# A ring of 20 weight slots in place of 16, another order of the experts, and one register load for each

**Profile.** How to read it: one execution, slowest core, us unless ns; L and a number is a source line. 1 busy time by engine, 2 the same in 40 slices (tenths; PEclk the granted TensorE clock), 3 DMA queues, 4 the chain that set the end, 5 groups by cost and what they waited for, 6 DMA issues and landing times.

```text
span 1451.2 us, 26669 instructions
## 1 busy us (share of the span) xinstructions
PE 1163.9 (80%) x10619; PEld 568.0 (39%) x10619; DVE 325.6 (22%) x829; ACT 319.5 (22%) x616; POOL 43.6 (3%) x114
## 2 busy tenths in 40 slices
PE   2999999995797669887788876988778876986666
PEld 1787777863243113343233421333223431331112
DVE  2044357644211011111012111121111211120012
ACT  1118873112112111111111121112111121121111
POOL 4000000030000000000000000000000000000000
PEclk9999999997799779998899997999989999997888
DMA  9744537535289999369997899958999999999991
GB/s 322 279 181 171 197 117 254 195 116 231 117 343 416 416 415 417 126 268 418 417 415 287 335 414 416 417 235 334 415 417 406 405 415 416 416 416 416 416 416 66
DMA packets 95550, 467.58 MB, mean 322 GB/s; under 512 B 8462, under 2 KB 9720, under 8 KB 59560
## 3 DMA queue, kind: packets, MB, share of 16 engines
q1 hardware_dynamic: 93040, 463.50, 79.3%
q10 hardware_dynamic: 2024, 1.72, 0.4%
q0 software_dynamic: 368, 0.57, 0.1%
HBM read 464.71 MB, written 1.05 MB: 321 GB/s over the span
## 4 chain that ended last, share of the span: by engine, by line
PE 53%; SPq 21%; DMA 13%; DVE 8%; issue 4%; ACT 1%; ACTq 0%; POOLq 0%; POOL 0%; DVEq 0%
SPq L397 21%; PE bank L949 17%; DMA ring<-in_w_up_dram 11%; PE y_ps L733 10%; PE bank L974 9%; PE y_ps L813 3%; PE bank L907 2%; PE y_ps L845 2%; PE y_ps L927 2%; DMA b_router_b<-in_b_router_dram 1%; PE bank L963 1%; DVE bd_x L1325 1%; DVE mod_add L1328 1%; DVE bd_x L1321 1%; DVE kz L1341 1%
## 5 line engine op out<-in xcount | busy, mean ns | idle before, releaser
L949 PE MATMUL bank<-ring,bd_a 128*32 128x512 f32 x3392 | 452.9, 660 | 75.9 <-DMA ring<-in_w_up_dram 73.9
L974 PE MATMUL bank<-ring,bd_a 128*32 128x256 f32 x3392 | 209.7, 393 | 47.6 <-DMA ring<-in_w_down_dram 27.9
L949 PEld LDWEIGHTS bank<-ring,bd_a 128*32 128x32 f32 x3392 | 105.1, 116 | 346.8 <-issue 169.9
L974 PEld LDWEIGHTS bank<-ring,bd_a 128*32 128x32 f32 x3392 | 111.8, 112 | 133.0 <-DMA ring<-in_w_down_dram 40.1
L733 PE MATMUL y_ps<-ring 128*128 128x256 f32 x656 | 147.7, 382 | 2.0 <-DMA ring<-in_w_in_dram 1.1
L1321 DVE TENSOR_SCALAR bd_x<-bank 128x256 f32<-128x256 f32 x53 | 22.5, 424 | 559.1 <-PE bank L949 559.1
L733 PEld LDWEIGHTS y_ps<-ring 128*128 128x128 f32 x656 | 123.0, 190 | 26.5 <-issue 9.3
L623 ACT ACTIVATE page_n<-bank 128x256 f32<-128x256 f32 x54 | 20.7, 383 | 295.6 <-PE bank L907 295.6
L1341 DVE COPY kz<-bank 128x256 f32<-128x256 f32 x53 | 22.5, 424 | 276.2 <-PE bank L986 276.2
L631 ACT ACTIVATE pT<-bank 128x256 f32<-128x256 f32 x53 | 20.3, 383 | 267.5 <-PE bank L974 267.5
L927 PE MATMUL y_ps<-pT,kz 32*128 32x256 f32 x848 | 61.3, 402 | 13.4 <-DVE kz L1341 13.4
(11 more groups left out here) (295 smaller groups left out, 896.2 us busy)
## 6 DMA issues: line engine op xcount, KB each, us to landing
ring<-in_w_up_dram SPq DMA_DIRECT2D x256, 1024.0 KB, 19.6
ring<-in_w_down_dram SPq DMA_DIRECT2D x128, 1024.0 KB, 23.1
ring<-in_w_ada_dram SPq DMA_DIRECT2D x12, 2048.0 KB, 9.6
ring<-in_w_in_dram SPq DMA_DIRECT2D x10, 2048.0 KB, 8.8
ring<-in_w_br_attn_dram SPq DMA_DIRECT2D x2, 2048.0 KB, 9.7
ring<-in_w_br_lru_dram SPq DMA_DIRECT2D x2, 2048.0 KB, 11.7
ring<-in_w_mix_out_dram SPq DMA_DIRECT2D x2, 2048.0 KB, 8.6
x_tok<-in_x_dram SPq DMA_DIRECT2D x1, 1024.0 KB, 5.4
```

The costliest lines, as they stand in the source:

```text
L949: ins = pe.matmul(hu[32 * c:32 * c + 32, :], xgT[:, k % 2, k // 2, :], ring[:, at, 512 * c:512 * c + 512], start=False, stop=(k == KT - 1) ...
L974: ins = pe.matmul(dn[32 * r:32 * r + 32, 0:256], actT[:, P * b + 32 * q:P * b + 32 * q + 32], ring[:, at, D * b + 256 * r:D * b + 256 * r ...
```

**Starting point.**

| what | value |
|---|---|
| median of 3 runs | 1462.19 us |
| the profiled execution's own time | 1453.33 us |
| its span in the profile | 1451.2 us |
| TensorE matmul busy | 1163.9 us, 80% |
| VectorE, ScalarE busy | 22%, 22% |
| granted clock, mean | 0.925 |
| read from DRAM | 464.71 MB |
| written to DRAM | 1.05 MB |
| mean rate | 322 GB/s |

**Computes.**

```python
u = rms_norm(x, g_pre_mix) * (1 + scale1) + shift1
y = token_mixer(u, ...)
x = x + gate1 * rms_norm(y, g_post_mix)              # this is x1
u = rms_norm(x, g_pre_moe) * (1 + scale2) + shift2
# for each token the 4 experts with the largest logit, gates by softmax over the 4
for e in range(32):
    hu = u[tokens of e] @ w_up[e] + b_up[e]          # w_up[e]: 1024 x 2048, 8 MiB
    x_glu = minimum(hu[:, 0::2], 7.0)
    x_lin = clip(hu[:, 1::2], -7.0, 7.0)
    act = x_glu * sigmoid(1.702 * x_glu) * (x_lin + 1)
    y[tokens of e] += gate * (act @ w_down[e] + b_down[e])   # w_down[e]: 1024 x 1024, 4 MiB
x = x + gate2 * rms_norm(y, g_post_moe)
```

**Change tried.** The ring grows from 16 to 20 slots. Slots 16 to 19 are memory that the mixer's pages page_q, page_n, x_tok and page_x use before. x1 is written to the output's DRAM before the experts start and read back into a slot that is no longer needed at the end; y_out and gate2_b also lie in such slots. Gate 2's row is kept in mod_mul and spread over the partitions behind the last expert. The ranks' places are (13 (r + 1)) mod 31 + 1. The bias matmuls (b_down times gate, into PSUM) come before the first item in place of behind its expert's last up product. TensorE loads one register for each expert in place of two, ahead of the down product, and waits for the gates' transposed copy inside the items.

```diff
 BAYS = 4
-SLOTS = 16
+SLOTS = 20
 PER = 12
 T_S, T_PT, T_PV, T_RI = 18, 20, 21, 20
-SPREAD = 5
+SPREAD = 13
 LRU_SMALL = -0.85
...
             return ctx.enter_context(nc.semaphore(name))
-        ring = sb("ring", [P, SLOTS, 2048])
+        store = sb("store", [P, SLOTS * 2048 + 3 * KT])
+        ring = store[:, 0:SLOTS * 2048].rearrange("p (s n) -> p s n", s=SLOTS)
         bay = [ring[:, 2 * b:2 * b + 2, :].rearrange("p s n -> p (s n)") for b in range(BAYS)]
         xcT, rT, iT, eT = [ring[:, 8 + j, :].rearrange("p (k t) -> p k t", k=KT) for j in range(4)]
-        x_tok = sb("x_tok", [P, TH, D])
+        x_tok = ring[:, 18, :].rearrange("p (h d) -> p h d", h=TH)
         page_u = ring[:, 12, :]
-        page_q = sb("page_q", [P, 2048])
-        page_x = sb("page_x", [P, KT, 3 + S])
+        page_q = ring[:, 16, :]
+        page_x = store[:, 19 * 2048:].rearrange("p (k t) -> p k t", k=KT)
         page_g = sb("page_g", [P, 2048])
...
         page_a = ring[:, 15, :]
-        page_n = sb("page_n", [P, 2048])
+        page_n = ring[:, 17, :]
         tiles = lambda page: page[:, :].rearrange("p (k t) -> p k t", k=KT)
...
         hT = page_x[:, :, 3:3 + S]
-        y_out, u2 = halves(page_q), halves(page_g)
+        u2 = halves(page_g)
         u2T = tiles(page_u)
         scale2_b, shift2_b = page_a[:, 0:D], page_a[:, D:2 * D]
-        gate1_b, gate2_b = page_n[:, 0:D], page_n[:, D:2 * D]
+        gate1_b = page_n[:, 0:D]
         b_up_raw = page_u[0:E, :]
...
         ones = sb("ones", [P, P])
-        bd_a = sb("bd_a", [P, KT, P])
-        bd_x = sb("bd_x", [P, KT, P])
+        bd = sb("bd", [P, 2, KT, P])
+        bd_a, bd_x = bd[:, 0, :, :], bd[:, 1, :, :]
         vec_rows = page_a[0:C_END, 512:512 + P]
...
         bsel = of_sc(CAP // 2, rows=3 * E, dt=BF16)
-        flat_of = lambda t: t.rearrange("p a b -> p (a b)")
-        xgT_flat = flat_of(bd_a[:, 0:2, :])
+        of_mod = carve(mod_add[:, :, :].rearrange("p a b -> p (a b)"))
+        xgT_flat, actT, glu, lin, sig, act_sb = (of_mod(S) for _ in range(6))
         xgT = xgT_flat.rearrange("p (b j s) -> p b j s", b=2, j=4)
-        actT = flat_of(bd_a[:, 2:4, :])
-        glu = flat_of(bd_x[:, 0:2, :])
-        lin = flat_of(bd_x[:, 2:4, :])
-        sig = mod_add[:, 0, 0:256]
-        act_sb = mod_add[:, 1, 0:256]
-        rows = pT[:, :, :, :].rearrange("p a b c -> p (a b c)")[:, 0:256]
+        of_pT = carve(pT[:, :, :, :].rearrange("p a b c -> p (a b c)"))
+        rows, xg_tok = of_pT(256), of_pT(256)
         ohgT = of_kz(S)
...
         b_up_parts = mod_mul[0:3 * E, 1:3, :].rearrange("p a b -> p (a b)").bitcast(BF16)
-        act_kept = page_q[:, :].rearrange("p (b n) -> p b n", b=8)
-        xg_tok = page_n[:, 0:256]
+        gate2_rows = mod_mul[:, 0, :]
+        act_kept = bd[:, :, :, :].rearrange("p a k n -> p (a k n)").rearrange("p (b n) -> p b n", b=8)
         scrap = halves(page_q)
...
         bank = [y_ps[:, i, :] for i in range(4)]
-        bank += [ctx.enter_context(nc.psum_tensor(f"bank{i}", [P, 512], F32)) for i in range(4, 8)]
+        gate2_ps = ctx.enter_context(nc.psum_tensor("gate2_ps", [P, 2, 512], F32))
+        bank += [gate2_ps[:, i, :] for i in range(2)]
+        bank += [ctx.enter_context(nc.psum_tensor(f"bank{i}", [P, 512], F32)) for i in (6, 7)]
         proj = [bank[j][:, 0:256] for j in range(2)]
...
         out_done = sem("out_done")
+        x1_kept = sem("x1_kept")
+        x1_back = sem("x1_back")
+        y_biased = sem("y_biased")
+        gate2_done = sem("gate2_done")
         x_v = x.rearrange("b (h p) d -> (b p) h d", p=P)
...
             return (PER * p + j) % SLOTS, (PER * p + j) // SLOTS
+        x1_slot, x1_uses = slot_of(E - 2, KT)
+        x1 = ring[:, x1_slot, :].rearrange("p (h d) -> p h d", h=TH)
+        y_slot, y_uses = slot_of(E - 2, KT + 1)
+        y_out = ring[:, y_slot, :].rearrange("p (h d) -> p h d", h=TH)
+        gate2_slot, gate2_uses = slot_of(E - 2, KT + 2)
+        gate2_b = ring[:, gate2_slot, 0:D]
         plan = loads()
...
                 sp.dma_start(dst, src).then_inc(bay_in[n % BAYS], 16)
-            for n in (1, 2, 3, 0):
-                b = n
-                last = max(q for q in range(L_END) if q % BAYS == b)
-                sp.wait_ge(load_used, last + 1)
-                for k in (2 * b, 2 * b + 1):
-                    sp.dma_start(ring[:, k, :], up_v[0, :, k, :]).then_inc(w_slot[k], 16)
             sp.wait_ge(hg_ready, 1)
...
                              down_v[0, :, q, :, :]).then_inc(w_slot[8 + q], 16)
+            for n in range(L_LRU, L_END):
+                sp.wait_ge(load_used, n + 1)
+                for k in (2 * (n % BAYS), 2 * (n % BAYS) + 1):
+                    sp.dma_start(ring[:, k, :], up_v[0, :, k, :]).then_inc(w_slot[k], 16)
+            sp.wait_ge(x1_ready, TH)
+            sp.dma_start(out_v, x_tok[:, :, :]).then_inc(x1_kept, 16)
             sp.wait_ge(tab_ready, 1)
...
                         sp.wait_ge(slot_used[k], used)
+                    elif k == 18:
+                        sp.wait_ge(x1_kept, 16)
+                    elif k == 19:
+                        sp.wait_ge(y_biased, 1)
                     if j < KT:
...
                     sp.dma_start(dst, src).then_inc(w_slot[k], 16)
+            sp.wait_ge(slot_used[x1_slot], x1_uses + 1)
+            sp.dma_start(x1, out_v).then_inc(x1_back, 16)
         @block.gpsimd
...
                 pick_bias(i + 1).then_inc(bsel_ready, 1)
+            g.wait_ge(x1_back, 16)
             for h in range(TH):
                 g.wait_ge(out_scaled, h + 1)
-                g.tensor_tensor(x_tok[:, h, 0:384], x_tok[:, h, 0:384], y_out[:, h, 0:384], ALU.add)\
+                g.tensor_tensor(x1[:, h, 0:384], x1[:, h, 0:384], y_out[:, h, 0:384], ALU.add)\
                  .then_inc(out_ready[h], 1)
...
             a.dma_start(b_down_sb, b_down.rearrange("l e d -> (l e) d")).then_inc(route_in, 16)
-            for n, dst in enumerate((gate1_b, shift2_b, scale2_b, gate2_b)):
+            for n, dst in enumerate((gate1_b, shift2_b, scale2_b)):
                 a.wait_ge(spread_done, n // 2 + 1)
...
                 a.wait_ge(out_ready[h], 2)
-                a.dma_start(out_v[:, h, :], x_tok[:, h, :]).then_inc(out_done, 16)
+                a.dma_start(out_v[:, h, :], x1[:, h, :]).then_inc(out_done, 16)
             a.wait_ge(out_done, 16 * TH)
...
             branch(L_ATTN, attnT, 0)
-            def spread(m):
+            def spread(m, parts):
                 pe.wait_ge(mod_vec, m + 1)
-                for j in range(4):
+                for j in parts:
                     ins = pe.matmul(bank[2 + j][:, :], ones[32 * j:32 * j + 1, :], mod_add[32 * j:32 * j + 1, m, :],
...
             pe.wait_ge(hg_ready, 1)
-            spread(1)
+            spread(1, range(4))
             branch(L_LRU, geluT, KT)
             pe.wait_ge(spread_copied, 4)
-            spread(2)
+            spread(2, range(2))
             pe.wait_ge(merged, KT)
...
                 if h == 1:
-                    pe.wait_ge(spread_copied, 8)
+                    pe.wait_ge(spread_copied, 6)
                 for cc in range(2):
...
                     for r in range(4):
-                        pe.matmul(y_ps[:, r, 256 * h:256 * h + 256], gateT[:, P * h:P * h + P],
+                        ins = pe.matmul(y_ps[:, r, 256 * h:256 * h + 256], gateT[:, P * h:P * h + P],
                                   b_down_sb[:, 256 * r:256 * r + 256], start=(h == 0), stop=False, skip_group_check=True)
+                        if h == TH - 1 and r == 3:
+                            ins.then_inc(y_biased, 1)
             def up(i, p, last):
...
                 ins.then_inc(ohgT_done, 1)
+            def end_of(p):
+                return pe.value_load(tab[0:1, p + 1:p + 2], min_val=1, max_val=ITEMS - 1)
             pe.wait_ge(tab_ready, 1)
-            n_items = pe.value_load(tab[0:1, E:E + 1], min_val=E, max_val=ITEMS - 1)
             gather(0)
+            biases()
             turn_gathered(0)
+            first, end = 0, end_of(0)
             pe.wait_ge(b_up_ready, 1)
             for p in range(E):
-                first, end = items_at(pe, p)
-                if p:
-                    pe.wait_ge(ohgT_ready, first)
                 with pe.If(first + 1 < end):
...
                         up(i, p, False)
+                        if p:
+                            pe.wait_ge(ohgT_ready, first)
                         turn_act(i)
                 up(end - 1, p, True)
-                if p == 0:
-                    biases()
-                else:
+                if p:
                     combine(first - 1)
+                following = end_of(p + 1) if p < E - 1 else None
                 turn_act(end - 1)
...
                 down(end - 1, end, p, True)
-            combine(n_items - 1).then_inc(yacc_done, 1)
+                first, end = end, following
+            combine(first - 1).then_inc(yacc_done, 1)
+            for j in (2, 3):
```

(16 more changed lines are left out.)

**Predicted.** The prediction took the weight stream to bound the expert stage. Its terms, -40 (slots), -4 (spacing), -9 (last place), -1 (register load) and +2 us (gate 2), sum to -52 us: 1410 us, between 1393 and 1430.

**After the run.** Change in run time: -4.0%.

| what | before | after |
|---|---|---|
| median | 1461.81 us, 4 runs (1453.96 to 1464.58) | 1401.37 us, 4 runs (1398.27 to 1404.90) |
| ratio, 95% interval | | 0.9596 (0.9549 to 0.9642) |
| the profiled execution's own time | 1453.33 us | 1398.27 us |
| its span | 1451.2 us | 1395.9 us |

The kernel is 60 us faster; the two profiled executions differ by 55 us. Executions of one and the same kernel lie up to 12 us apart (the kernel before took 1450 to 1463 us in 13 further runs), so a few microseconds between two medians prove nothing. The lines of the page of the changed kernel follow: span, TensorE's share, the granted clock and the rate in 40 slices (now 34.9 us each), and the DRAM traffic. The first line of rates answers to the earlier trace rows.

The account below looks back on a forecast made before the run.

Parts of the forecast that it names:

- What bounds the stage: In the expert stage the weight stream bounds: 30 us per expert at 416 GB/s, 968 us against TensorE's 860 us.
- Four slots let the stream run 10 us further in each of four stalls, -40 us: Behind expert 0, the five-item and both four-item experts, four more slots of 2.5 us each shorten every stall: -40 us.
- The stall in the down products stays: In the expert stage, what the stream loses while down slots wait for the last item stays; no gain counted.
- Spacing the two-item experts away from the big ones, -4 us: With ranks thirteen places apart, two-item experts no longer stand right ahead of big ones, where TensorE is late: -4 us.
- One item fewer in the last place, -9 us: Behind the last up weights TensorE has 16 us less, but the last down piece lands 10 us after them: -9 us.
- Gate 2, the biases, one register load, x1 in DRAM, +1 us in all: Gate 2 at the end +2 us, one register load -1 us; early biases cost little, x1's copy is hidden.
- The way to the other side: The down-side stall takes back the gain, x1's copy delays expert 0's loads, the end path costs: 1470 us; slower, chance 0.02.

**Why the prediction was right, and where it missed.**

The forecast was 1410 us (1393 to 1430), faster; measured were 1401.37 us. (An item is up to 32 tokens of one expert; a stall is what the weight stream loses against its full rate of 417 GB/s behind an expert of three or more items; the end is the time behind the stream.) The main cause of the gain is the deeper ring: with the four added slots left unused the kernel took 1440.58 us, 39 us more. The second is that the last expert has one item and no longer two: with the old order alone put back, ranks 5 places apart, it took 1414.64 us, 13 us more.

- **What bounds the stage** was said to be the weight stream, 2.5 us for a piece of 1 MiB at 416 GB/s. That held: outside the stalls nearly all slices stand at 415 to 418 GB/s, in the kernels of before and after and in those between. The Trainium skill, "DMA: Bandwidth & Descriptors", section "Bandwidth", has 425 GB/s for 16 MB from HBM with the pair's other core idle; this trace lies 2% below that. The same section gives about 358 GB/s for each core when both of a pair stream, and in one place says that this limit binds transfers between HBM and SBUF; for one core running alone the trace speaks against that, as it holds 416 GB/s for hundreds of microseconds.
- **Four slots let the stream run 10 us further in each of four stalls, -40 us**: held. The stall behind expert 0 fell from 24.2 to 15.4 us, that of the five-item expert from 38.3 to 25.6, those of the four-item experts together from 42.1 to 22.2: 41.4 us in all. With 18 of the 20 slots in use the time was 1418.32 us, near the middle. The forecast had read 28 us behind expert 0 off the slices; windows of 5 us give 24.2, and the term of 10 us does not rest on it.
- **The stall in the down products stays**: held. Behind the five-item expert it is 12.9 us before and after. It was 12.9 to 13.6 us in every run, with 16, 18 and 20 slots. The added slots are full by then, and the up slots freed by the last item too; the queue stands for a down slot that only the last item frees (95.4 us of such waits in all, 102.2 before).
- **Spacing the two-item experts away from the big ones, -4 us**: this step failed. The stalls were 64.0 us with ranks 5 apart and 63.2 with 13 apart, at 20 slots, so the spacing gave 0.8 us and not 4. With 16 slots they were 108.1 and 105.5, 2.6 us. Why TensorE's being late behind a two-item expert costs so little was not tested.
- **One item fewer in the last place, -9 us**: the mechanism was right and the term was mis-sized. From the point where the stream falls below 250 GB/s the end went from 35.0 to 18.0 us, and from the last down landing from 29.1 to 16.8. Before, the last up piece landed at 1412.05 us and the end was 39 us behind it. The last down piece does land 10 us after the last up piece, as the forecast said, but what must follow it is 14 us, where the forecast's -9 leaves 20: 1381.5 to 1395.6 us with ranks 5 apart and all places moved on by one, where TensorE waits for that piece. That makes 39 - 24 = 15 us. The changed kernel gets 12 of them: its last up piece lands at 1368.8 us and the end is 27 us behind, since TensorE comes late out of the two items of the last place but one and waits for no landing at all. With ranks 5 apart and only the places moved on, so that the last has one item, the kernel took 1404.03 us in place of 1414.64: most of the gain of the order comes from there.
- **Gate 2, the biases, one register load, x1 in DRAM, +1 us in all**: held as a sum; the terms were not measured one by one. With 16 slots and ranks 5 apart, but all the rest of the change, the ratio to the kernel before was 0.9990 (0.9965 to 1.0016). With two register loads put back the time was 1397.41 us, no slower than the change.
- **The way to the other side**, that the second stall takes back what the first gives, did not come about: the five-item expert's second stall stayed 12.9 us while its first fell from 25.4 to 12.7. Nor did the copy of x1 hold the queue: behind it the queue still waited 25.5 us for the routing.

The forecast gain was 52 us; the profiled pair shows 55 and the medians 60. That the sum comes so near is in part luck. In the profiled pair the stalls gave 43 us where 44 were forecast, of which 4 were for the spacing that gave almost nothing; the end gave 17 where 7 were forecast, gate 2 included; and the rest of the span took back 5 where nothing was put.

x1's read is under way together with the last weights, but the traces show no delay of the last down piece by it: that piece lands 10.1 us behind the last up piece with the read issued 4 us after it (1371.4 and 1381.5 us, ranks 5 apart and places moved on by one), and 10.1 us behind it in the kernel before, which has no such read (1412.05 and 1422.1 us). What stays open is about 1 of the 5 us that the rest of the span gives back, and what each small part of the change costs by itself.

**What to carry to other kernels.**

When a steady stream feeds work that comes in lumps, a slot was worth its own load time in each stall it could shorten (4 slots of 2.5 us, four stalls, 39 us), and nothing elsewhere: count the stalls in the rate by slices, and multiply. What the deeper ring can't reach are slots freed only by the last user of a lump; those need another order of freeing, not more slots. And look at what stands in the last place: work behind the last load counts in full, while the same work in the middle hid behind the stream. One item fewer in the last place took away 16 us of TensorE's work and gave 11 us, as the last down piece sets a floor.

**What the runs showed of the hardware.**

TensorE's clock made a moved piece of work dearer. The 16 bias matmuls took 3.65 us in the kernel before, where they stood behind the first expert's up products:

```profile
...
405.88 3.65 PE y_ps L935 x16
...
```

Ahead of the first item they take 7.12 us, since they run at the low one of the two levels, 0.50 of full speed or 1.2 GHz. Between 360 and 370 us, in the routing, TensorE's matmuls are busy 4.4 us of 10 at that clock. In the changed kernel (windows, columns as above, the granted clock third from the end):

```profile
...
375.00:380.00 5.00, 5.00 (x13) 3.40 (x13) 0.00 (x0) 0.92 (x1) 0.00 (x0) 0.50 1.02 423
380.00:385.00 5.00, 5.00 (x26) 1.31 (x30) 0.65 (x2) 0.00 (x0) 0.00 (x0) 0.51 1.02 429
385.00:390.00 5.00, 5.00 (x60) 1.66 (x56) 0.00 (x0) 1.67 (x2) 0.00 (x0) 1.00 1.01 424
...
```

In the kernel before the clock was full from 380 us on, a little earlier:

```profile
...
375.00:380.00 5.00, 5.00 (x32) 1.19 (x28) 0.05 (x1) 0.00 (x0) 0.00 (x0) 0.58 1.01 421
380.00:385.00 5.00, 5.00 (x54) 1.49 (x46) 0.28 (x1) 1.67 (x2) 0.14 (x1) 1.00 0.26 111
...
```

The first item's eight up pieces begin at 381.16 us in the changed kernel. The stall behind expert 0 shrank by 8.8 us and not by 10. With 16 slots and the biases already ahead of the first item it was 24.8 and 25.3 us, against 24.2 in the kernel before, and from there the four slots took 10.3 and 9.9 us: about 1 us is lost by the rest of the change at this place.

The move also gives something back. In the kernel before TensorE was busy without a gap during the bias matmuls, and yet the granted clock fell to 0.50 right behind them, from 410 to 413 us, so that the first down product took 5.28 us:

```profile
...
405.00:410.00 5.00, 5.00 (x32) 3.45 (x28) 2.49 (x7) 0.42 (x1) 0.21 (x1) 0.99 1.02 424
410.00:415.00 5.00, 5.00 (x64) 2.44 (x58) 0.00 (x0) 0.38 (x1) 0.00 (x0) 0.67 1.01 413
...
```

The same product takes 3.65 us in the changed kernel (at 414.14 us), where only items stand ahead of it. The Trainium skill, "TensorE: Matmul & The Clock Gate", Part 1, calls the throttled state the default that activity releases; the trace agrees for the routing, with 0.50 in both kernels from 360 us on, and for the items' dense work, with 1.00 from 380 us (before) and 385 us (after). Both kernels also have bias matmuls at which TensorE was busy throughout and the clock did not follow: it stayed at 0.50 through their 7.12 us in the changed kernel, and fell to 0.50 right behind their 3.65 us in the kernel before.

At the end of the kernel before, where TensorE waits for the last pieces (busy 2.1 of 5 us from 1405 to 1410 us), the clock fell to 0.50 as well, and the first half of the last item's up product took 5.04 us (at 1417.13 us) in place of 3.44.
